# Sparse attention and sample attention cut in two and run in turns

## The chip, the cores and the metric

The kernel runs on one core of a Trainium2 chip. A core has TensorE (PE) for matrix products, VectorE (DVE), ScalarE (ACT), GpSimd (POOL) and SyncE (SP), which issues the transfers between the chip's main memory and the on-chip memory. The engines run side by side and wait for one another by semaphores. The metric is the time of one execution in microseconds on the device, as the median of several runs.

## The reference, cut to what matters

One layer is computed for a prompt of 1040 rows (16 of them learned) and for 8 sample sequences of 8 new rows, each with 1024 cached rows in pages of 128. Two attention branches stand beside each other. Only their sample part and the sparse prompt part matter here.

```python
oa = sweep_query_blocks(                       # prompt, branch A: sparse attention
    lambda q, q_i, w_i, qp: dsa_attend(q, q_i, w_i, qp, ka, va, ki, pos_p, top_k_p), (qa, qi, wi), pos_p)
...
oa_s = dsa_attend(qa_s, qi_s, wi_s, pos_s, ka_all, va_all, ki_all, kpos_s, top_k_s)   # samples, branch A
ob_s = stick_breaking_attend(qb_s, pos_s, kb_all, vb_all, kpos_s)                     # samples, branch B
```

`dsa_attend` is a softmax attention over the keys that an index score has chosen; `stick_breaking_attend` takes `exp(log_sigmoid(z) + sums of log_sigmoid(-z) from the end)` in place of a softmax. `ka_all` and the like are a sample's cached pages, gathered by a page table, with its 8 new rows behind them. Both branches have 8 heads of 64.

## The kernel before

The program is a row of blocks. At the end of a block all engines meet, and the next block begins when they have. The blocks that matter here are, in this order, the stick-breaking attention of the prompt (`stick`), the sparse attention of the prompt (`sparse`), the attention of the samples (`sample_attn`) and the merge of the branches (`merge`).

`sparse` goes through four pairs of heads in a hardware loop. A pair has a set-up, in which TensorE turns the rows of queries and keys over and ScalarE copies them out, and then nine tiles of query rows. For a tile, TensorE multiplies queries by keys, VectorE adds the mask and takes the maximum (L1432), ScalarE takes the exponential (L1396), VectorE divides (L1448), TensorE turns the weights over (L1337), ScalarE copies them out (L1406), TensorE multiplies by the values (L1348) and VectorE copies the result out (L1419). The tiles overlap, each engine working on another. SyncE stores a pair's output at its end (L1292), then loads the next pair's value rows (L1286), and loads the next query and key rows once this pair's are turned.

`sample_attn` works on units: a unit is two samples in one branch, so there are eight, with even ones in branch A (softmax) and odd ones in branch B (stick-breaking). A half is one sample of a unit; it has 8 pages of keys and 8 of values, 256 KB each. `SampleLoads` holds a ring of three halves of keys and three of values. `sparse` fills the ring in its own time (`load_ahead`): halves 0, 1, 2 of the keys in pairs 0, 1, 2 and of the values in pairs 1, 2, 3. In `sample_attn` SyncE refills a place in the ring once the half in it has been used. The page numbers are read into SyncE's registers first (L1512).

A unit on TensorE: it turns a page of keys over, four transpositions into one of two PSUM buffers (`turn`, L1650), which ScalarE and VectorE empty in turn (L1768, L1850); after four pages it multiplies (`score`, L1662); after both halves it turns the weights of the *previous* unit over and multiplies them by that unit's values (`turn_probs`, `weigh`: L1678, L1694). So unit u's weights are made while unit u + 1's keys are turned, and only the last unit has no other beside it. `sum_heads` (L1705) and `collect` close a unit two units later. A branch B unit gives ScalarE and VectorE more to do: logarithm, scan, difference (L1787 to L1801, L1879 to L1896).

Ahead of the first unit stands a set-up: GpSimd clears buffers and spreads the queries (L1625, L1631), TensorE turns queries and new keys over (L1712, L1717), ScalarE and VectorE copy them out. The order of the work on every engine is written out by hand; the numbers that the semaphores are compared with come from `base`, `page_group` and `prob_group`, which count the uses of the two PSUM buffers.

Of the kernel before, what the change touches and what calls it, by code (L numbers as in the profile page):

```python
# [40 lines left out]
P = 128  # L41
# [1184 lines left out]
def sparse(nc, ctx, proj, ident, q_rows, k_rows, rows_in, selection, out_t, loads):  # L1226
# [3 lines left out]
    def sb(name, shape, dt=F32):  # L1230
        return ctx.enter_context(nc.sbuf_tensor(f"sp_{name}", shape, dt, align_bytes=64))

    def sem(name):
        return nc.alloc_semaphore(f"sp_{name}")

    NS, NTB, R = 4, 2, 3
    DOTS = [(t, c, a, w, hh) for t in range(NT) for c, (a, w) in enumerate(chunks(key_width(t))) for hh in range(2)]
# [4 lines left out]
    v_rows = sb("v_rows", [P, NT, P])  # L1242
# [8 lines left out]
    dots = [ctx.enter_context(nc.psum_tensor(f"sp_dots{b}", [P, 512], F32)) for b in range(NS)]  # L1251
    turned = [ctx.enter_context(nc.psum_tensor(f"sp_turned{b}", [P, 4, P], F32)) for b in range(NTB)]
    o = [ctx.enter_context(nc.psum_tensor(f"sp_o{b}", [P, P], F32)) for b in range(2)]
    v_in = sem("v_in")
# [20 lines left out]
    with nc.Block() as block:  # L1275
        @block.sync
        def _(sp):
            stored.credit(sp)

            def load_rows(i):  # L1280
                sp.dma_start(q_rows[:], tiled[:, :, bass.ds(O_QA + P * i, P)]).then_inc(rows_in, 16)
                sp.dma_start(k_rows[:], tiled[:, :, bass.ds(O_KA + P * i, P)]).then_inc(rows_in, 16)

            def body(i, last):
                sp.wait_ge(used.sem, used.at(i, -1))
                sp.dma_start(v_rows[:], tiled[:, :, bass.ds(O_VA + P * i, P)]).then_inc(v_in, 16)  # L1286
                if not last:
# [4 lines left out]
                sp.dma_start(out_t[bass.ds(i, 1), :, 0:NP_ROWS].rearrange("a p n -> p (a n)"),  # L1292
                             o_all[:, 0:NP_ROWS]).then_inc(stored.sem, 16)
            def load_ahead(i):
                if i == 0:
                    sp.wait_ge(loads.numbers_in, 16)
                    numbers.extend(loads.page_numbers(sp, h) for h in range(2))
                    loads.load_rows(sp, loads.A)
                    loads.load_rows(sp, loads.B)
                    loads.load_masks(sp)  # L1300
                if i < 3:
                    loads.load_keys(sp, i, numbers[i % 2])
                if i >= 1:
                    loads.load_values(sp, i - 1, numbers[(i - 1) % 2])

            numbers = []
            loads.load_numbers(sp)
            for i in range(PAIRS):
                body(i, i == PAIRS - 1)
            sp.wait_ge(stored.sem, stored.at(PAIRS - 1, 0))  # L1310

        @block.tensor
        def _(pe):
# [38 lines left out]
            with pe.Fori(0, PAIRS) as i:  # L1352
                pe.wait_ge(rows_in, 32 * i + 32)
# [9 lines left out]
                for n in range(NT + 3):  # L1363
# [4 lines left out]
                    if n == 2:  # L1368
                        pe.wait_ge(v_in, 16 * i + 16)
# [4 lines left out]
        def _(act):  # L1374
# [3 lines left out]
            with act.Fori(0, PAIRS) as i:  # L1378
# [31 lines left out]
        def _(dve):  # L1410
            for x in (masked, lowest, parted, shared, o_out):
                x.credit(dve)
            with dve.Fori(0, PAIRS) as i:
# [113 lines left out]
def sample_attn(nc, ctx, loads, own2, spread, mine, strict, forbid, ident, out_ts, next_weights, next_place, next_in):  # L1527


    def sb(name, shape, dt=F32):  # L1530
        return ctx.enter_context(nc.sbuf_tensor(f"sa_{name}", shape, dt, align_bytes=64))

    def sem(name):
        return nc.alloc_semaphore(f"sa_{name}")
# [1165 lines left out]
```

## Time and profile before

| | us |
|---|---|
| median of 3 runs | 2394.51 (2391.71 to 2394.83) |
| the profiled execution, time | 2393.49 |
| its span, first to last instruction | 2391.5 |
| `sparse`, 931.14 to 1111.23 | 180.09 |
| `sample_attn`, 1111.23 to 1310.09 | 198.86 |

A stretch in the table of busy times further down begins and ends where TensorE goes from one pair or unit to the next: a unit begins with the first page that it turns over. The busy time of TensorE counts matmuls as they are modelled to end; PEclk is the mean clock that TensorE was granted, 1.00 being 2.4 GHz and 0.50 being 1.2 GHz. The DMA share is the mean busy share of the 16 DMA engines. In the timeline each row has its start, its duration, and in square brackets how long its engine had been idle and who released it; "issue" names nobody.

### The profile page before, as it was taken

To read this page: it belongs to the slowest core of one execution; us is meant where nothing else is said; L and a number is where in the kernel's file an instruction comes from. 1 tells how busy PE (TensorE), PEld (TensorE's weight loads), DVE (VectorE), ACT (ScalarE), POOL (GpSimd) and SP (SyncE) were. 2 spreads that over 40 slices of the span, in tenths; PEclk is the share of its full clock that TensorE was granted. 3 is DMA by queue.
4 is the path that set the end of the run, shared out by engine and by line. 5 is a ranking of instruction groups with operands and counts; after the bars stand their busy time and mean duration, and the time that the engine had idled before them with its cause. 6 is when DMAs were issued, how large, how long until landed. Compare 5 with 4: busy or idle time off the path is not lost. (4 is left out here: it accounts for less than half of the span.)

```text
span 2391.5 us, 36882 instructions
## 1 busy us (share of the span) xinstructions
PE 2142.7 (90%) x13337; PEld 1775.6 (74%) x13337; DVE 1444.0 (60%) x2439; ACT 766.1 (32%) x1421; POOL 182.6 (8%) x120
## 2 busy tenths in 40 slices
PE   4876999999997887887876989899999999999995
PEld 4833888888885555555554878689999999999994
DVE  4448967664587776654443543336656656666566
ACT  4046011111216776664433432222122122122122
POOL 0000000000007884001000000000000000000000
PEclk7988999999999898998998999999999999999997
DMA  4321222232223101540899532021011111111102
GB/s 152 100 50 53 88 84 84 84 119 83 84 69 91 40 29 47 168 163 22 313 356 330 180 116 95 0 75 53 26 53 50 29 53 37 41 53 33 46 21 88
DMA packets 186052, 218.73 MB, mean 91 GB/s; under 512 B 28828, under 2 KB 119324, under 8 KB 184796
## 3 DMA queue, kind: packets, MB, share of 16 engines
q1 hardware_dynamic: 185300, 217.20, 27.7%
q8 instruction: 65, 1.06, 0.2%
q14 instruction: 39, 0.32, 0.0%
q10 hardware_dynamic: 648, 0.15, 0.0%
HBM read 181.17 MB, written 36.13 MB: 91 GB/s over the span
## 5 line engine op out<-in xcount | busy, mean ns | idle before, releaser
L2434 DVE TENSOR_TENSOR x_all<-x_all,ff_down 128x512 f32<-128x512 f32 x396 | 269.9, 688 | 159.3 <-PE ff_down L2338 159.1
L2323 PE MATMUL ff_up<-m_hi,ff_up_hi 128*128 128x368 f32 x1056 | 348.2, 330 | 8.1 <-DVE ff_up_lo L2411 8.1
L2324 PE MATMUL ff_up<-m_lo,ff_up_hi 128*128 128x368 f32 x1056 | 349.0, 331 | 0.0
L2325 PE MATMUL ff_up<-m_hi,ff_up_lo 128*128 128x368 f32 x1056 | 347.3, 329 | 0.0
L419 PE MATMUL pr_acc<-pr_w_hi,h_hi 128*128 128x512 f32 x720 | 281.0, 390 | 16.3 <-DVE pr_w_lo L356 16.3
L420 PE MATMUL pr_acc<-pr_w_lo,h_hi 128*128 128x512 f32 x720 | 280.7, 390 | 0.0
L421 PE MATMUL pr_acc<-pr_w_hi,h_lo 128*128 128x512 f32 x720 | 280.6, 390 | 0.0
L819 DVE TENSOR_SCALAR_CACHE_REDUCE bi_flags<-scores,bi_thr 128x384 bf16<-128x384 f32 (+6 forms) x231 | 215.9, 992 | 1.2
L2323 PEld LDWEIGHTS ff_up<-m_hi,ff_up_hi 128*128 128x128 f32 x1056 | 198.8, 188 | 9.3 <-DVE ff_up_lo L2411 8.5
L2324 PEld LDWEIGHTS ff_up<-m_lo,ff_up_hi 128*128 128x128 f32 x1056 | 198.7, 188 | 0.8
L2325 PEld LDWEIGHTS ff_up<-m_hi,ff_up_lo 128*128 128x128 f32 x1056 | 198.8, 188 | 0.0
L1218 DVE TENSOR_TENSOR_SCAN st_rest<-st_rest 128x128 f32<-128x128 f32 (+8 forms) x72 | 154.4, 2200 | 49.4 <-ACT st_prob L1177 49.1
L339 ACT ACTIVATE pr_staged<-pr_acc 128x512 f32<-128x512 f32 x72 | 43.2, 600 | 398.7 <-PE pr_acc L421 398.7
L419 PEld LDWEIGHTS pr_acc<-pr_w_hi,h_hi 128*128 128x128 f32 x720 | 135.5, 188 | 44.5 <-DVE pr_w_lo L356 16.4
L1071 POOL TENSOR_TENSOR st_prob<-st_prob,st_rest 128x127 f32<-128x127 f32 (+8 forms) x72 | 164.9, 2320 | 27.8 <-DVE st_rest L1218 27.8
L2336 PE MATMUL ff_down<-ff_down_hi,ff_g_hi 128*128 128x512 f32 x396 | 155.1, 392 | 5.8 <-issue 5.8
L421 PEld LDWEIGHTS pr_acc<-pr_w_hi,h_lo 128*128 128x128 f32 x720 | 135.5, 188 | 28.3
L420 PEld LDWEIGHTS pr_acc<-pr_w_lo,h_hi 128*128 128x128 f32 x720 | 135.6, 188 | 28.1
L2338 PE MATMUL ff_down<-ff_down_hi,ff_g_lo 128*128 128x512 f32 x396 | 155.2, 392 | 0.0
L2337 PE MATMUL ff_down<-ff_down_lo,ff_g_hi 128*128 128x512 f32 x396 | 155.2, 392 | 0.0
L2365 ACT ACTIVATE ff_g_hi<-ff_g 128x1152 fp32r<-128x1152 f32 x22 | 25.7, 1169 | 293.3 <-DVE ff_g L2419 293.3
L356 DVE TENSOR_TENSOR pr_w_lo<-w_raw,pr_w_hi 128x2048 fp32r<-128x2048 f32 x20 | 44.9, 2287 | 119.7 <-ACT pr_w_hi L327 119.7
(273 smaller groups left out, 3572.6 us busy)
## 6 DMA issues: line engine op xcount, KB each, us to landing
out_proj<-pr_staged SPq DMA_DIRECT2D x90, 256.0 KB, 2.0
up_raw<-in_w_up SPq DMA_DIRECT2D x44, 512.0 KB, 4.9
w_raw<-in_w_in SPq DMA_DIRECT2D x10, 2048.0 KB, 8.1
sa_keys<-in_cache_k_a SPq DMA_DIRECT2D x64, 256.0 KB, 4.5
sa_values<-in_cache_v_a SPq DMA_DIRECT2D x64, 256.0 KB, 7.6
sa_keys<-in_cache_k_b SPq DMA_DIRECT2D x64, 256.0 KB, 6.5
sa_values<-in_cache_v_b SPq DMA_DIRECT2D x64, 256.0 KB, 5.5
ff_down_raw<-in_w_down SPq DMA_DIRECT2D x22, 512.0 KB, 3.5
```

What stands on the lines that cost most here:

```text
L419: pe.matmul(out, hi[:, c, at], w_hi[s][:, c, 0:width], start=c == 0, stop=False)
L420: pe.matmul(out, hi[:, c, at], w_lo[s][:, c, 0:width], start=False, stop=False)
L421: ins = pe.matmul(out, lo[:, c, at], w_hi[s][:, c, 0:width], start=False, stop=c == KC - 1)
L819: return dve.tensor_scalar(self.flags_of(j), self.of_tile(j), self.thr[:, j:j + 1], None, op, ALU.add, accum_out=self.count[:, j:j + 1])
L1071: pool.tensor_tensor(x, x, rest[g % R][hh][0:r, 1:w], ALU.mult).then_inc(weighed, 1)
L2323: pe.matmul(up[n][:], w, hi[:, c, at], start=c == 0, stop=False)
L2324: pe.matmul(up[n][:], w, lo[:, c, at], start=False, stop=False)
L2325: ins = pe.matmul(up[n][:], w_rest, hi[:, c, at], start=False, stop=c == KC - 1)
L2336: pe.matmul(down[n][:], g_hi[:, at], down_hi[:, cols], start=True, stop=False)
L2337: pe.matmul(down[n][:], g_hi[:, at], down_lo[:, cols], start=False, stop=False)
L2338: pe.matmul(down[n][:], g_lo[:, at], down_hi[:, cols], start=False, stop=True).then_inc(down_done, 1)
L2434: dve.tensor_tensor(at, at, down[n][:], ALU.add).then_inc(down_added.sem, 1)
```

## The change

`sparse` and `sample_attn` take the pairs or the units that they are to do, and each runs twice: pairs 0 and 1 (`sp`), units 0 to 3 (`sa`), pairs 2 and 3 (`sq`), units 4 to 7 (`sb`). Semaphores of `sa` and `sq` are cleared and given back ahead of `sb`. The ring of pages, its semaphores and the rows of queries, keys and values are shared by the halves. All of the first six ring places are filled in pairs 0 and 1. In `sa`, SyncE goes on beyond the eighth half and loads the keys of halves 8, 9 and 10; their values are loaded in pairs 2 and 3. The value rows of a pair are loaded at the end of the pair before it, across the block's end too. Within a sample block, TensorE turns the first four pages over ahead of the query set-up, and the set-up and its buffers are half as wide, for two units of a branch instead of four.

```diff
-def sparse(nc, ctx, proj, ident, q_rows, k_rows, rows_in, selection, out_t, loads):
+def sparse(nc, ctx, tag, pairs, proj, ident, q_rows, k_rows, rows_in, v_rows, v_in, selection, out_t, load_ahead):
...
+            if FIRST == 0:
+                load_values(0)
+            for i, p in enumerate(pairs):
+                if p + 1 < PAIRS:
                     sp.wait_ge(qk_turned.sem, qk_turned.at(i, 4))
-                    load_rows(i + 1)
-                load_ahead(i)
+                    load_rows(p + 1)
+                load_ahead(sp, p)
                 sp.wait_ge(o_out.sem, o_out.at(i, NT - 1))
...
+                if p + 1 < PAIRS:
+                    sp.wait_ge(used.sem, used.at(i, -1 + NT))
+                    load_values(p + 1)
+            sp.wait_ge(stored.sem, stored.at(COUNT - 1, 0))
...
-            with pe.Fori(0, PAIRS) as i:
-                pe.wait_ge(rows_in, 32 * i + 32)
+            with pe.Fori(0, COUNT) as i:
+                pe.wait_ge(rows_in, 32 * i + 32 * (FIRST + 1))
...
-def sample_attn(nc, ctx, loads, own2, spread, mine, strict, forbid, ident, out_ts, next_weights, next_place, next_in):
+def sample_attn(nc, ctx, tag, units, loads, own2, spread, mine, strict, forbid, ident, out_ts, load_next):
...
-    NU, RING, HALVES, IN_HALF = NB, loads.RING, loads.HALVES, loads.IN_HALF
+    NU, RING, IN_HALF = len(units), loads.RING, loads.IN_HALF
+    HALVES, FIRST, I0, NI = 2 * NU, 2 * units[0], units[0] // 2, NU // 2
+    LAST = FIRST + HALVES == loads.HALVES
...
     def page_group(h, j):
+        if h == 0 and j < 4:
+            return j
         return base(h // 2) + 8 * (h % 2) + j
...
             load_keys(RING)
             load_keys(RING + 1)
-            for h in range(RING + 2, HALVES):
-                load_keys(h)
-                load_values(h - 2)
-            load_values(HALVES - 2)
-            load_values(HALVES - 1)
+            for h in range(RING + 2, HALVES + RING):
+                if h < HALVES or not LAST:
+                    load_keys(h)
+                if h - 2 < HALVES:
+                    load_values(h - 2)
+            load_next(sp)
...
+            for j in range(4):
+                turn(0, j)
             pe.wait_ge(zeroed, 2)
             for b in range(2):
                 pe.wait_ge(widened, b + 1)
-                for i in range(NB // 2):
+                pe.wait_ge(emptied[b], 2)
+                for i in range(NI):
...
-                for j in range(4):
+                for j in range(4) if u else ():
                     turn(2 * u, j)
...
+            for h in (0,) if p == 0 else (1, 2):
+                loads.load_keys(sp, h, numbers[h % 2])
+                loads.load_values(sp, h, numbers[h % 2])
...
+            for h in (0,) if p == 2 else (1, 2):
+                loads.load_values(sp, SPLIT + h, numbers[h % 2])
...
+            sparse_pairs("sp", range(0, 2), load_first_samples)
+            with nc.cleanup_on_exit():
+                with ExitStack() as ctx:
+                    sample_attn(nc, ctx, "sa", range(0, SPLIT // 2), loads, *attn, lambda sp: None)
+                sparse_pairs("sq", range(2, PAIRS), load_more_values)
```

The order of TensorE's work is shown at two places. The first is the start of the sample block, from the end of the sparse block on; a row is a line of the program, the operation, the tile written and the tiles read, and how many in a row. `sa_soft` holds the spread queries, `sa_keys` the pages. Before:

```order
L1275 UNCONDITIONAL_BRANCH
L1642 UNCONDITIONAL_BRANCH
L1712 MATMUL sa_turned<-c_ident,sa_soft 128x128 x8
L1717 MATMUL sa_turned<-c_ident,sa_new_keys 128x64 x8
L1650 MATMUL sa_turned<-c_ident,sa_keys 128x128 x32
L1662 MATMUL sa_z<-sa_keys_t,sa_q_t_0 32x512 x4
L1650 MATMUL sa_turned<-c_ident,sa_keys 128x128 x16
L1662 MATMUL sa_z<-sa_keys_t,sa_q_t_0 32x512 x4
L1667 MATMUL sa_z<-sa_new_keys_t,sa_q_t_0 32x8 x4
L1650 MATMUL sa_turned<-c_ident,sa_keys 128x128 x16
L1662 MATMUL sa_z<-sa_keys_t,sa_q_t_1 32x512 x8
```

In the changed kernel, the same place:

```order
L1274 UNCONDITIONAL_BRANCH
L1640 UNCONDITIONAL_BRANCH
L1649 MATMUL sa_turned<-c_ident,sa_keys 128x128 x16
L1714 MATMUL sa_turned<-c_ident,sa_soft 128x128 x4
L1719 MATMUL sa_turned<-c_ident,sa_new_keys 128x64 x8
L1649 MATMUL sa_turned<-c_ident,sa_keys 128x128 x16
L1661 MATMUL sa_z<-sa_keys_t,sa_q_t_0 32x512 x4
L1649 MATMUL sa_turned<-c_ident,sa_keys 128x128 x16
L1661 MATMUL sa_z<-sa_keys_t,sa_q_t_0 32x512 x4
L1666 MATMUL sa_z<-sa_new_keys_t,sa_q_t_0 32x8 x4
L1649 MATMUL sa_turned<-c_ident,sa_keys 128x128 x16
L1661 MATMUL sa_z<-sa_keys_t,sa_q_t_1 32x512 x8
```

Sixteen transpositions, the first four pages, stand ahead of the set-up now; the query transpositions are four instead of eight, those of the new keys are the same eight.

The second place is behind the weighing of unit 2 (`sa_values`), when the scores of unit 3 are done. Before, the pages of unit 4 follow at once:

```order
L1694 MATMUL sa_z<-sa_values,sa_prob_t 32x128 x64
L1698 MATMUL sa_z<-sa_new_values,sa_prob_new_t 32x128 x4
L1650 MATMUL sa_turned<-c_ident,sa_keys 128x128 x16
L1705 MATMUL sa_z<-c_spread,sa_own 128x64
L1650 MATMUL sa_turned<-c_ident,sa_keys 128x128 x16
L1662 MATMUL sa_z<-sa_keys_t,sa_q_t_0 32x512 x4
L1650 MATMUL sa_turned<-c_ident,sa_keys 128x128 x16
L1662 MATMUL sa_z<-sa_keys_t,sa_q_t_0 32x512 x4
```

In the changed kernel the weights of unit 3 are turned over and weighed by themselves, and the block ends:

```order
L1693 MATMUL sa_z<-sa_values,sa_prob_t 32x128 x64
L1697 MATMUL sa_z<-sa_new_values,sa_prob_new_t 32x128 x4
L1704 MATMUL sa_z<-c_spread,sa_own 128x64
L1677 MATMUL sa_turned<-c_ident,sa_prob 128x128 x8
L1680 MATMUL sa_z<-c_ident,sa_prob_new 64x128
L1693 MATMUL sa_z<-sa_values,sa_prob_t 32x128 x64
L1697 MATMUL sa_z<-sa_new_values,sa_prob_new_t 32x128 x4
L1704 MATMUL sa_z<-c_spread,sa_own 128x64
L1586 UNCONDITIONAL_BRANCH
L1301 UNCONDITIONAL_BRANCH
L1341 UNCONDITIONAL_BRANCH
L1341 ISA
```

The weighing of unit 3 has moved from behind the keys of unit 4 to a place with no pages around it, and the next sparse block's loop (L1341) follows.

## Rows read from the trace of the kernel before

**Rows 1.** Busy time by stretch: us, busy (count) by engine, PEclk, DMA share, GB/s.
```profile
931.14:932.11 0.97, 0.00 (x0) 0.00 (x0) 0.00 (x0) 0.69 (x1) 0.00 (x0) 0.50 0.00 0
932.11:977.86 45.75, 39.07 (x349) 27.22 (x349) 28.26 (x104) 31.15 (x74) 0.00 (x0) 0.92 0.51 126
977.86:1020.47 42.61, 35.79 (x353) 24.75 (x349) 28.33 (x105) 29.70 (x73) 0.00 (x0) 1.00 0.48 153
1020.47:1063.95 43.48, 37.12 (x352) 25.38 (x349) 28.51 (x105) 30.06 (x73) 0.00 (x0) 0.96 0.46 150
...
1107.93:1111.23 3.30, 0.00 (x0) 0.00 (x0) 0.17 (x1) 0.00 (x1) 0.00 (x1) 0.81 0.39 161
1111.23:1135.87 24.64, 17.94 (x129) 11.58 (x129) 7.82 (x14) 7.11 (x12) 6.56 (x14) 0.75 0.12 31
1135.87:1155.87 20.00, 18.00 (x267) 12.50 (x258) 7.61 (x13) 7.87 (x14) 0.30 (x1) 1.00 0.73 259
1155.87:1177.92 22.05, 18.40 (x264) 12.76 (x260) 11.44 (x17) 8.57 (x15) 0.30 (x1) 1.00 1.05 386
1177.92:1198.10 20.18, 18.17 (x264) 12.77 (x260) 7.80 (x14) 7.98 (x15) 0.29 (x1) 1.00 0.85 297
1198.10:1270.28 72.18, 59.09 (x781) 40.59 (x777) 30.86 (x48) 25.12 (x45) 0.88 (x3) 0.93 1.01 362
1270.28:1290.68 20.40, 18.31 (x263) 12.77 (x259) 8.18 (x15) 10.11 (x17) 0.29 (x1) 1.00 0.87 309
1290.68:1310.09 19.41, 7.93 (x150) 6.68 (x149) 6.14 (x10) 2.44 (x6) 0.29 (x1) 0.77 0.89 333
```

**Rows 2.** Waits of TensorE in the sample stage: total us, times, longest.
```profile
PE sa_turned L1650 <- DMA sa_keys<-in_cache_k_a: 4.7, 2, 2.4
```

**Rows 3.** Timeline, start of the sample stage: start, us, engine, line, what [idle <-releaser].
```profile
1108.18 0.33 SPq L1292 DMA_DIRECT2D out_t_a<-sp_o_all  x1
...
1111.23 0.98 POOL L1625 MEMSET sa_q_t<- 128x512 f32 x2 [188.26 <-POOLq L1275]
...
1116.51 1.09 PE L1712 MATMUL sa_turned<-c_ident,sa_soft 128*128 128x128 f32 x4 [8.58 <-POOL sa_soft L1631]
...
1120.50 5.61 PE L1650 MATMUL sa_turned<-c_ident,sa_keys 128*128 128x128 f32 x28
...
1124.16 0.69 DVE L1850 COPY sa_keys_t<-sa_turned 128x512 f32<-128x512 f32 x1 [0.89 <-PE sa_turned L1650]
```

**Rows 4.** Timeline of TensorE, last weighing of the sample stage.
```profile
1305.72 0.27 PE L1694 MATMUL sa_z<-sa_values,sa_prob_t 128*32 128x128 f32 x1 [1.53 <-issue]
```

**Rows 5.** Timeline of SyncE at two seams: start, us, queue, line, what.
```profile
724.92 0.33 SPq L311 DMA_DIRECT2D out_proj<-pr_staged  x1
728.37 0.50 SPq L961 DMA_DIRECT2D sample_mask<-bi_flags  x1
...
927.94 0.34 SPq L1052 DMA_DIRECT2D out_t_b<-st_o_all  x1
931.14 0.29 SPq L1489 DMA_DIRECT2D sa_page_no<-in_pages  x1
```

**Rows 6.** DMA issues by line: count, KB each, median us to landing.
```profile
out_proj<-pr_staged SPq DMA_DIRECT2D x90, 256.0 KB, 2.0
...
out_t_b<-st_o_all SPq DMA_DIRECT2D x4, 520.0 KB, 2.8
```

**Rows 7.** Tile of the sparse outputs: its stores' landing.
```profile
DMA to landing us min/median/max: 2.6/3.1/3.2
```

**Rows 8.** Timeline of SyncE in pairs 0 and 1.
```profile
966.64 4.95 SPq L1517 DMA_DIRECT2D sa_keys<-in_cache_k_a  x8
...
987.53 3.72 SPq L1517 DMA_DIRECT2D sa_values<-in_cache_v_a  x8
```

**Rows 9.** Tile of the value rows: durations ns min/median/max, first and last start.
```profile
L1348 PE MATMUL sp_o<-sp_prob_t,sp_v_rows x720: 179/272/477, 943.3 to 1107.7; 128*64 128x128 f32 x144, 128*64 128x16 f32 x32, 16*64 16x16 f32 x4
...
DMA to landing us min/median/max: 4.1/4.9/5.0
```

More of the change, by code:

```diff
@@ L1250, in sparse @@
     o_all = sb("o_all", [P, ROWS])
[L1251 to L1254, printed above, removed]
+    dots = [ctx.enter_context(nc.psum_tensor(f"{tag}_dots{b}", [P, 512], F32)) for b in range(NS)]
+    turned = [ctx.enter_context(nc.psum_tensor(f"{tag}_turned{b}", [P, 4, P], F32)) for b in range(NTB)]
+    o = [ctx.enter_context(nc.psum_tensor(f"{tag}_o{b}", [P, P], F32)) for b in range(2)]
     qk_turned = Steps(sem("qk_turned"), 5)
@@ L1293, in body @@
                              o_all[:, 0:NP_ROWS]).then_inc(stored.sem, 16)
[L1294 to L1304, printed above, removed]
@@ L1569, in flat, with slot, loaded @@
         return z[b][:].rearrange("p a n -> p (a n)")[:, 0:SK]
+    def slot(h):
+        return (FIRST + h) % RING
+    def loaded(h):
+        return IN_HALF * ((FIRST + h) // RING + 1)
     def base(u):
@@ L1646, in turn @@
                 if j == 0:
[L1647 to L1648 removed]
+                    pe.wait_ge(keys_in[slot(h)], loaded(h))
+                if g >= 2:
+                    pe.wait_ge(emptied[g % 2], g // 2)
                 for p in range(PAIRS):
[L1650 removed]
+                    ins = pe.transpose(turned[g % 2][:, cols(p)], keys[slot(h)][:, j, cols(p)], ident[:])
                 ins.then_inc(turns[g % 2], 1)
@@ L1710, in _ @@
                 pe.wait_ge(widened, b + 1)
-                for i in range(NB // 2):
+                pe.wait_ge(emptied[b], 2)
+                for i in range(NI):
                     ins = pe.transpose(turned[b][:, cols(i)], q_wide[b][:, i, :, :].rearrange("p a d -> p (a d)"), ident[:])
@@ L2597, in program, with load_first_samples, load_more_values, sparse_pairs @@
         loads = SampleLoads(nc, load_scope, proj, caches, a["pages"], sample_mask)
-        with mask_scope, ExitStack() as ctx:
-            sparse(nc, ctx, proj, c["ident"], *sparse_rows, sparse_in, selection, out_ts[0], loads)
+        attn = c["own2"], c["spread"], c["mine"], c["strict"], c["forbid"], c["ident"], out_ts
+        def load_first_samples(sp, p):
+            if p == 0:
+                loads.load_numbers(sp)
+                sp.wait_ge(loads.numbers_in, 16)
+                loads.load_rows(sp, loads.A)
+                loads.load_rows(sp, loads.B)
+                loads.load_masks(sp)
+            numbers = [loads.page_numbers(sp, h) for h in range(2)]
+            for h in (0,) if p == 0 else (1, 2):
+                loads.load_keys(sp, h, numbers[h % 2])
+                loads.load_values(sp, h, numbers[h % 2])
+        def load_more_values(sp, p):
+            numbers = [loads.page_numbers(sp, h) for h in range(SPLIT, SPLIT + 2)]
+            for h in (0,) if p == 2 else (1, 2):
+                loads.load_values(sp, SPLIT + h, numbers[h % 2])
+        def sparse_pairs(tag, pairs, load_ahead):
+            with ExitStack() as ctx:
+                sparse(nc, ctx, tag, pairs, proj, c["ident"], *sparse_rows[0:2], sparse_in, sparse_rows[2], sparse_v_in,
+                       selection, out_ts[0], load_ahead)
+        SPLIT = NB
+        with mask_scope:
+            sparse_pairs("sp", range(0, 2), load_first_samples)
+            with nc.cleanup_on_exit():
+                with ExitStack() as ctx:
+                    sample_attn(nc, ctx, "sa", range(0, SPLIT // 2), loads, *attn, lambda sp: None)
+                sparse_pairs("sq", range(2, PAIRS), load_more_values)
         with nc.cleanup_on_exit():
```

110 lines of the change are left out of this document (55 added, 55 removed).

## The prediction, made before the changed kernel ran

> **What bounds the kernel now.** The chain of waits on the page is nearly empty here, so I read the stage by its stretches: first the table of busy times, cut where TensorE passes from one head pair or one unit to the next [rows 1]. A sparse pair takes 42.61 to 45.75 us. A sample unit takes 20.00 to 22.05 us, alternating between the unit that follows a softmax unit and the one that follows a stick-breaking unit, as long as its pages are there. The three units from 1198.10 to 1270.28 take 72.18 us, where the same three kinds earlier take 22.05 + 20.18 + 22.05 = 64.28: 7.90 us more. The transfers' share is 1.01 in that stretch, the clock 0.93 instead of 1.00. Second, the table of waits, for TensorE alone: the wait for pages is real but small, two waits of 4.7 us in all for one of the caches [rows 2]. Third, the timeline at the start of the sample stage [rows 3] and in its drain [rows 4]: these are the stretches in which TensorE does little. Of the 24.64 us of the first unit, 9.27 pass before the first page transposition; of the 19.41 us after the last weighing of unit 6, TensorE is busy for 7.93 [rows 1]. So units with their pages present are bound by TensorE with its two evacuating engines, three or four units by the transfers, and the two ends by a dependency chain.
>
> **What goes.** The ring of three key halves and three value halves is full at the start of the sample stage now, and no unit from 1135.87 to 1198.10 is longer than its kind. With the second half starting on a full ring too, units 4 to 6 become units 0 to 2 of a second half, and the 7.90 us go. What is late next there is the evacuation of the transposed pages, as in the earlier units.
>
> **The start of a sample stage.** TensorE now starts on four pages at once and comes to the query set-up after. Before: the block starts at 1111.23, the set-up's first transposition is at 1116.51, the first page at 1120.50, and the fourth page's copy ends at 1124.16 + 0.69 = 1124.85 [rows 3], 13.6 us after the start. After: about 0.4 us until TensorE begins, four pages as long as before (1124.85 − 1120.50 = 4.35), then the set-up (1120.50 − 1116.51 = 4.0) with half the query transpositions: about 8.8 to 9.1 us. GpSimd's preparation, 5.28 us before (1111.23 to 1116.51) and now with half the query tiles, ends under the pages. I take 4.5 us off, so a start of 24.64 − 4.5 = 20.14. Bounds: 0, if the set-up only moves behind and nothing overlaps, and 9.27, if all that stands ahead of the first page vanished; the value is nearest to the rows of the two pieces.
>
> **Sample side, sum.** A half is start, unit 1, unit 2, a last unit and a drain: 20.14 + 20.00 + 22.05 + 20.40 + 19.41 = 102.0 us [rows 1]. Two halves are 204.0. Before: 24.64 + 20.00 + 22.05 + 20.18 + 72.18 + 20.40 + 19.41 = 198.86. So +5.1 us: the second start and the second drain cost more than the vanished waits and the earlier pages give back. In the drain the last unit's own chain (log, sums from the end, power, turned, weighed, summed) has no next unit to lie beside, and splitting gives unit 3 such a drain too.
>
> **Sparse side, sum.** Pairs 0 and 1 run as before, pair 2 now starts a block.
> - Its entry: 0.97 us from the block's start to TensorE's first instruction [rows 1].
> - Its first pair: pair 0, after such an entry, takes 45.75 at a clock of 0.92, pair 2 in the loop 43.48; I take the 2.27 us. Bounds: 0 and 45.75 − 42.61 = 3.14.
> - One more exit, from TensorE's last product to the next block: 3.30 us, which is the last store's landing.
> - The value rows of pair 2 are now loaded behind the first half's last store. That store landed in 2.6 us at best and 3.1 in the middle [rows 7]; in the loop such a load follows it. I take 0.5, bounds 0 and 0.6.
> - The clearing of semaphores, with a barrier, between the second sparse half and the second sample half. The trace has one such seam: store at 724.92, next block at 728.37, 3.45 us with a landing of 2.0, so 1.45 behind it; a seam without it is 927.94 to 931.14, 3.20 with a landing of 2.8, so 0.4 behind it [rows 5, 6]. I take 1.0; bounds 0 and 1.45.
> Sum: 0.97 + 2.27 + 3.30 + 0.5 + 1.0 = 8.0 us.
>
> **Edits costed at nothing.** SyncE gets more to issue in fewer pairs. In pair 0, it is now done with the keys at 966.64 + 4.95 = 971.6 [rows 8]; eight value loads more (0.62 us each, as those) and the wait for the page table, moved behind the pair's rows (2.0 us, an estimate by the shortest landing in [rows 6]), bring it to 978.6, against the pair's end at 977.86. The store and the next pair's value rows are then up to 0.7 us late. The value rows land in 4.9 us, and TensorE first uses them at 943.3, 11.2 us into its pair [rows 9], so 5.6 us are in hand; beyond that it costs one for one. In pair 1 its last page issue ends at 987.53 + 3.72 = 991.25 [rows 8], and the pair ends at 1020.47: 29 us for 16 more issues (10 us) and a second reading of 16 page numbers. Nothing is queued behind these but the pair's store. In the first sample half the last three key loads are for the second half; the third is issued behind the last value load, where the branch weights stand now, with half their bytes, and the outputs' stores come behind it as they did. The stage that follows the second half starts as before.
>
> **Together.** +5.1 + 8.0 = +13.2 us on the profiled execution's 2393.49 us (its span, 2391.5, and 2.0 around it): 2406.7. The median of the runs shown, 2394.51, is 1.0 higher; I forecast 2407.
>
> **Rivals.**
> 1. *The transfers bound the whole sample stage.* Six halves of 2.1 MB, 12.6 MB, leave it, at 386 GB/s [rows 1] 32.6 us. Against that stand the 8.0 us on the sparse side, TensorE's idle part of a second drain (19.41 − 7.93 = 11.5) and of a second start (24.64 − 17.94 − 4.5 = 2.2): −10.9 us, 2382.6. For it: a share of 1.05 in 1155.87 to 1177.92 already. Against it: that unit has its pages, and its successor, with a share of 0.85, is back at 20.18. It decides from the point where units with a full ring run well under 20 us. The Trainium skill (Perfetto Trace Analysis, Optimization Strategy) says that where the contended engine changes between regimes, interleaving them may help; by that rule the result is this rival. The trace agrees that the regimes differ (share 0.46 in the third sparse pair, 1.01 later), but shows only 7.90 us to win. Chance 5%.
> 2. *Cheap seams.* The second entry has no slow first pair (−2.27), clearing and the load behind the store are free (−1.5), the start gains 6 instead of 4.5 twice (−3.0), and the stall of 1.53 us in the last weighing, for which no engine is named [rows 4], falls away once: +4.9, 2398.4. For it: set-up and pages can overlap. Against it: pair 0 shows the slow entry. Chance 15%, half of it under 4.8 us.
> 3. *The ring isn't full when the second half starts*, because the values of halves 8 to 10 or the keys issued in the first drain come late, and the 7.90 us stay: 2414.6. Against it: two pairs are 88 us for 6.3 MB of values. Chance 6%.
>
> **How the numbers follow.** The forecast has 74%; its own range, with the start's gain between 3 and 6 and the other bounds above, is 2401 to 2412. The range for 8 in 10 reaches to rivals 2 and 3: 2399 to 2414. What a measurement can tell from no change is 0.2%, 4.8 us. Slower: 74 + 6 + half of rival 2, with a little off for the forecast's own low edge: 0.85. Within: 0.10. Faster: 0.05.
>
> **What would show it.** In the changed profile: no waits of TensorE for pages in the second sample half, its units 20 to 22 us; TensorE's first page transposition within 1 us of a sample block's start and the first unit near 20 us; two drains of about 19 us; pair 2 about 45 us after an entry of 1 us; seams of 3 to 4.5 us. I am wrong if units with a full ring run under 20 us, if a drain is well under 19, or if the pages come late again.

## The result and the profile after

The changed kernel takes 2416.82 us (median of 4 runs, 2414.01 to 2419.15) against 2393.11 us for the kernel before (4 runs, 2390.83 to 2394.83): 23.7 us slower, a ratio of 1.0105, 95% interval 1.0092 to 1.0117. The forecast was slower by 13; the time lies above its range. The profiled execution took 2419.15 us, its span 2417.4. Of the twelve runs of a later version, the kernel with all three edits of order, one is of a slower kind (2578.83 us at a mean clock of 0.82 instead of 0.95); it is left out of that kernel's median, which would be 2399.76 with it.

The table of busy times by stretch of the changed kernel answers to [rows 1]; the cuts are the first product of a pair or block, the first page of a unit, and the last product of a block. The columns are as there.

```profile
938.07:983.78 45.71, 39.06 (x349) 27.18 (x349) 28.26 (x104) 31.06 (x74) 0.00 (x0) 0.92 0.44 115
983.78:1032.52 48.74, 37.58 (x351) 25.58 (x348) 28.51 (x105) 28.81 (x72) 0.00 (x0) 0.93 0.81 274
1032.52:1036.23 3.71, 0.00 (x0) 0.03 (x1) 0.17 (x1) 0.03 (x1) 0.04 (x1) 0.70 0.71 217
1036.23:1054.07 17.84, 16.59 (x124) 10.46 (x125) 7.56 (x14) 6.86 (x12) 4.26 (x10) 0.87 0.23 73
1054.07:1074.07 20.00, 18.00 (x267) 12.50 (x258) 7.61 (x13) 7.88 (x14) 0.30 (x1) 1.00 0.73 245
1074.07:1096.12 22.05, 18.40 (x264) 12.76 (x260) 11.44 (x17) 8.57 (x15) 0.30 (x1) 1.00 1.05 385
1096.12:1116.37 20.25, 18.24 (x263) 12.77 (x259) 8.19 (x15) 10.12 (x17) 0.29 (x1) 1.00 0.89 316
1116.37:1137.44 21.07, 10.53 (x149) 8.99 (x149) 6.15 (x10) 2.22 (x5) 0.29 (x1) 0.68 0.91 319
1137.44:1141.08 3.64, 0.00 (x1) 0.03 (x1) 0.00 (x0) 0.22 (x1) 0.00 (x0) 0.83 0.12 20
1141.08:1188.28 47.20, 42.27 (x349) 29.43 (x349) 28.33 (x104) 29.26 (x72) 0.00 (x0) 0.83 0.25 71
1188.28:1230.93 42.65, 35.85 (x351) 24.75 (x348) 28.32 (x105) 28.45 (x72) 0.00 (x0) 1.00 0.37 125
1230.93:1234.88 3.95, 0.01 (x2) 0.04 (x1) 0.17 (x1) 0.04 (x1) 0.04 (x1) 1.00 0.33 135
1234.88:1252.72 17.84, 15.94 (x125) 10.04 (x125) 7.56 (x14) 6.86 (x12) 4.25 (x10) 0.90 0.12 35
...
1316.59:1331.40 14.81, 7.78 (x150) 6.81 (x149) 6.14 (x10) 2.22 (x5) 0.30 (x1) 0.77 1.00 381
1331.40:1342.75 11.35, 0.01 (x1) 0.03 (x1) 2.50 (x3) 3.82 (x5) 0.00 (x0) 0.63 0.70 224
```

From the first sparse product to the first product of the stage that follows there are 404.68 us; in the kernel before it is 385.06 (932.14 to 1317.20). That is 19.6 of this execution's surplus. Another 6 us lie ahead of the sparse stage, in code that isn't touched (938.07 against 932.14), and are taken up below. (A *seam* is the stretch between the last product of one block and the first of the next; a *drain* is what follows the last unit's pages, its weights and sums alone; the *last product* is TensorE's last in the block.) Three stretches stand out. Pair 1 takes 48.74 us where [rows 1] has 42.61. The first half's drain, from 1116.37 to TensorE's last product, takes 21.07 us, the second half's 14.81. And the two starts, 17.84, are shorter than forecast.

TensorE's timeline in the changed kernel names what it waited for in the first two (start, duration, instruction, and in brackets the idle time and its releaser):

```profile
995.64 2.08 PE L1314 MATMUL sp_dots<-sp_k_t,sp_q_t 64*128 64x512 f32 x4 [4.80 <-DMA sp_v_rows<-out_proj]
...
1132.75 3.48 PE L1693 MATMUL sa_z<-sa_values,sa_prob_t 128*32 128x128 f32 x64 [3.49 <-DMA sa_values<-in_cache_v_b]
```

Neither wait was there before. The product that waits at 995.64 stands at 985.01 in the kernel before, without idle time, and the first product that reads the value rows comes 2.0 us after it; the last weighing (1299.92) had waited 0.68 us for VectorE:

```profile
985.01 1.13 PE L1325 MATMUL sp_dots<-sp_k_t,sp_q_t 64*128 64x512 f32 x4
...
987.02 0.44 PE L1348 MATMUL sp_o<-sp_prob_t,sp_v_rows 128*64 128x128 f32 x4
...
1299.92 4.27 PE L1694 MATMUL sa_z<-sa_values,sa_prob_t 128*32 128x128 f32 x126 [0.68 <-DVE sa_prob_t L1850]
```

Both loads are issued by SyncE. In the kernel before it issued the value rows of pair 1 and the last values at these times:

```profile
978.55 0.43 SPq L1286 DMA_DIRECT2D sp_v_rows<-out_proj  x1
...
1288.78 3.66 SPq L1517 DMA_DIRECT2D sa_values<-in_cache_v_b  x8
```

Its timeline in the changed kernel is:

```profile
943.16 0.97 SPq L1478 DMA_DIRECT2D sa_page_no<-in_pages  x1
947.93 5.93 SPq L1485 DMA_DIRECT2D sa_q_rows<-out_proj  x16
...
981.39 5.11 SPq L1506 DMA_DIRECT2D sa_values<-in_cache_v_a  x8
986.55 0.61 SPq L1294 DMA_DIRECT2D out_t_a<-sp_o_all  x1
987.21 0.42 SPq L1284 DMA_DIRECT2D sp_v_rows<-out_proj  x1
...
1108.19 4.38 SPq L1506 DMA_DIRECT2D sa_values<-in_cache_v_b  x8
1117.52 4.47 SPq L1506 DMA_DIRECT2D sa_keys<-in_cache_k_a  x8
1122.09 4.29 SPq L1506 DMA_DIRECT2D sa_values<-in_cache_v_b  x8
1126.47 4.68 SPq L1506 DMA_DIRECT2D sa_keys<-in_cache_k_b  x8
1131.21 0.42 SPq L1615 DMA_DIRECT2D out_t_a<-sa_all_out  x1
```

In pair 0 SyncE stands for 4.8 us at the page table, until 947.93. So the store, due at the pair's end (983.78), goes out 2.8 us late, the value rows of pair 1 at 987.21, and they take 8.4 us to land (about 995.6) behind two megabytes of values and the store, where [rows 9] has 4.9 behind the store alone. TensorE asks for them 7.06 us into the pair (995.64 − 4.80 − 983.78). In the drain, the values of half 7 (1122.09) stand behind a reading of page numbers (1112.57 to 1117.52) and the keys of half 9, which nobody needs for 100 us.

### The profile page after: what moved, and what is told of

Its sections match the earlier page's. It is cut to its first block and busy times, and to the rows that moved or that the text cites. A ratio compares the mean times of both kernels' runs of the same rounds, so it can differ in the third digit from the quotient of the medians.

```text
span 2417.4 us, 37167 instructions
## 1 busy us (share of the span) xinstructions
PE 2157.7 (89%) x13345; PEld 1787.1 (74%) x13345; DVE 1445.0 (60%) x2445; ACT 767.1 (32%) x1423; POOL 182.4 (8%) x126
## 5 line engine op out<-in xcount | busy, mean ns | idle before, releaser
L2374 ACT ACTIVATE ff_g_hi<-ff_g 128x1152 fp32r<-128x1152 f32 x22 | 25.7, 1168 | 293.4 <-DVE ff_g L2428 293.4
```

## The experiments

Theory: the forecast's seams and starts are about right, and what is missing is SyncE's order, in these two places. Rivals: the seams themselves cost more; or the changed program slows the stages ahead.

**The page table first.** SyncE asks for the table at the front of the first sparse half:

```
             if FIRST == 0:
+                load_ahead(sp, -1)
                 load_values(0)
...
-            if p == 0:
-                loads.load_numbers(sp)
+            if p < 0:
+                loads.load_numbers(sp)
+                return
+            if p == 0:
                 sp.wait_ge(loads.numbers_in, 16)
```

> One edit of the changed kernel: the load of the page table is issued by SyncE at the front of the first sparse half, not inside pair 0. Theory (SyncE loses 4.8 us in pair 0 waiting for the table, so pair 0's store and the value rows of pair 1 go out late): the query rows of the sample stage follow the pair's rows without a gap of 4.8 us, the value rows of pair 1 are issued near 982 us instead of 987.2, TensorE's wait of 4.80 us for them falls to 0 to 1 us, pair 1 takes 43 to 45 us instead of 48.7; 4 to 5 us less than the changed kernel, about 2412. Rival (the value rows come late because 4 MB of pages are queued ahead of them on the transfer engines): they still take 8 us to land, the wait stays above 3 us, 0 to 2 us less, 2415 to 2417. On the 6 us that the stages ahead of the sparse stage took longer in the changed kernel's profile: if they belong to the run, TensorE's first sparse instruction is near 932 us here, if to the changed program, near 938.

Measured: 2410.91 us (6 runs, 2407.56 to 2414.71), ratio to the kernel before 1.0068 (1.0055 to 1.008), 5.9 us less than the changed kernel, whose own runs spread by 5 us. TensorE's and SyncE's timelines of this kernel at the same place:

```profile
986.92 2.08 PE L1315 MATMUL sp_dots<-sp_k_t,sp_q_t 64*128 64x512 f32 x4 [1.94 <-DMA sp_v_rows<-out_proj]
```

```profile
978.24 0.33 SPq L1295 DMA_DIRECT2D out_t_a<-sp_o_all  x1
978.62 0.43 SPq L1284 DMA_DIRECT2D sp_v_rows<-out_proj  x1
```

The value rows now go out 0.7 us after the pair's end (977.92) instead of 3.4, and the wait falls from 4.80 to 1.94. The theory holds for the larger part. The rest is the rival's: 986.92 − 978.62 is still 8.3 us until TensorE goes on. The pair takes 46.32 us, and 44.4 without the wait: its mean clock is 0.93, not 1.00.

**The values of half 0 later as well.** Beside the table, the eight value loads of half 0 move from pair 0 to pair 1:

```
-            for h in (0,) if p == 0 else (1, 2):
-                loads.load_keys(sp, h, numbers[h % 2])
-                loads.load_values(sp, h, numbers[h % 2])
+            for h in (0,) if p == 0 else (1, 2):
+                loads.load_keys(sp, h, numbers[h % 2])
+            for h in () if p == 0 else (0, 1, 2):
+                loads.load_values(sp, h, numbers[h % 2])
```

> The changed kernel with two edits: the page table is asked for first, as in the kernel with that edit alone (2410.91 us, TensorE still waiting 1.94 us for pair 1's value rows, pair 1 at 46.32 us and a clock of 0.93), and the eight value loads of half 0 are moved from pair 0 to pair 1. Theory (what was left came from the eight value loads ahead of the store and of the value rows, and the wait also takes the clock down from 1.00 to 0.93 for the rest of the pair): no wait, pair 1 at 42.6 to 43 us and a clock of 0.98 to 1.00, 3 to 4 us less than with the first edit, 2407. Rival 1 (the clock of pair 1 is low for another reason): the wait goes, the pair takes 44 to 44.5 us, 2409. Rival 2 (the first sample half then finds its values late): the wait moves into its units, 2410 to 2412.

Measured: 2407.98 us (5 runs, 2406.89 to 2408.79), ratio 1.0058 (1.0045 to 1.0071), 2.9 us less again. No wait is left in pair 1, which takes 43.66 us at a clock of 0.96 here, between the theory's 43 and the 44 of rival 1, and 42.69 at 1.00 in the kernel with all edits below. With the wait taken off, the pair had 43.9 us in the changed kernel and 44.4 with the table first. So the wait costs 0.3 to 1.7 us beside its own length, by which of the two pairs without a wait one compares with. In slices of 3 us the clock goes down to 0.54, 0.50 and 0.82 in the changed kernel, from the middle of the wait on; but it goes down to 0.74 and 0.69 here too, at the same place and without a wait. How much of the difference is the wait's is not shown.

**Values 7 ahead of the next keys.** In the first sample half the last value load goes ahead of the keys of halves 9 and 10:

```
-            for h in range(RING + 2, HALVES + RING):
+            for h in range(RING + 2, HALVES + 1):
                 if h < HALVES or not LAST:
                     load_keys(h)
-                if h - 2 < HALVES:
-                    load_values(h - 2)
+                load_values(h - 2)
+            load_values(HALVES - 1)
+            if not LAST:
+                load_keys(HALVES + 1)
+                load_keys(HALVES + 2)
```

> One edit of the changed kernel: in the first sample half SyncE issues the values of half 7 ahead of the keys of halves 9 and 10. Theory (the last weighing waits 3.49 us because its values are queued behind keys that the second half needs 100 us later): the wait goes, the first drain takes about 21 us instead of 24.7, units and the second half unchanged; 3 to 4 us less than the changed kernel, about 2413. Rival (values 7 wait for their buffer, freed only by the weighing of half 4, or for transfers already under way): a wait of 2 us or more stays, under 2 us are won, 2415 to 2417.

Measured: 2415.56 us (5 runs, 2412.93 to 2418.78), ratio 1.0088 (1.0075 to 1.0101): 1.3 us less, within what repeats differ by. SyncE's timeline of this kernel, and then TensorE's first row of the next block:

```profile
1129.00 0.70 SPq L1618 DMA_DIRECT2D out_t_a<-sa_all_out  x1
1129.75 0.87 SPq L1618 DMA_DIRECT2D out_t_b<-sa_all_out  x1
```

```profile
1137.22 1.08 PE L1350 MATMUL sq_dots<-c_ident,sp_q_rows 128*128 128x128 f32 x4 [9.71 <-issue]
```

The wait for values is gone, and TensorE's last product ends at 1127.50, 35.08 us after the last unit's first page instead of 41.32. But the stores come behind the keys, land 5.5 and 5.9 us after their issue, and the next block starts 9.7 us after the last product instead of 3.64. What the weighing won, the stores lost: neither theory had that, and the median tells it as no gain.

**The keys of halves 9 and 10 in pair 3.** They leave the first sample half altogether:

```
-                if h < HALVES or not LAST:
+                if h < HALVES or h == HALVES and not LAST:
                     load_keys(h)
...
             for h in (0,) if p == 2 else (1, 2):
+                if h:
+                    loads.load_keys(sp, SPLIT + h, numbers[h % 2])
                 loads.load_values(sp, SPLIT + h, numbers[h % 2])
```

> One edit of the changed kernel: the keys of halves 9 and 10 are asked for in pair 3, beside the values of the same halves, and not in the first sample half. Theory (these loads stand ahead of values 7 and of the first half's output stores, on SyncE and on the transfer engines; with values 7 alone put ahead of them the wait of 3.49 us went, and the next block then began 9.72 us after TensorE's last product instead of 3.64, since the stores came behind the keys): now both go, from the last weighing to the first product of pair 2 about 18.5 to 20 us instead of 24.7, pairs 2 and 3 and the second half as they are, 5 to 6 us less than the changed kernel, about 2411. Rival (the key loads then come too late for the second half, or hold up pair 3's own rows): TensorE waits for pages in the second half or pair 3 takes over 44 us, 2415 or more.

Measured: 2408.14 us (5 runs, 2402.39 to 2415.31), ratio 1.0053 (1.004 to 1.0066), 8.7 us less than the changed kernel, more than expected, with runs wide apart; the profiled one is the slowest of them, and like the changed kernel's it has its first sparse product late, at 938.88. The trace has the 5.9 us that the theory wanted: the last unit and drain 35.38 instead of 41.32 us, the next block 3.64 us after it, pair 3 at 42.64, no wait for pages in the second half. The rival is out.

**All three edits of SyncE's order.** The table first, the values of half 0 in pair 1, the keys of halves 9 and 10 in pair 3.

> The changed kernel with all three edits of SyncE's order: page table first, values of half 0 in pair 1, keys of halves 9 and 10 in pair 3. Theory (what the prediction missed is SyncE's order alone, in two places that don't touch each other): the gains add, 5.9 for the table as measured, 3 to 4 for the values, 5 to 6 for the keys, so 14 to 16 us less than the changed kernel, 2401 to 2403; what is left over the kernel before, 8 to 10 us, is the seams. Rival (part of the prediction's miss is not SyncE's but the seams'): about 2407 or more.

Measured: 2399.35 us (11 runs, 2394.92 to 2405.86), ratio 1.0028 (1.0019 to 1.0037), 17.5 us less than the changed kernel, a little below the expected 2401 to 2403; 5.9 + 2.9 + 8.7 is 17.5, so the gains add, though the runs of one kernel lie 2 to 13 us apart and the match to the tenth is chance. Its table of busy times by stretch:

```profile
932.32:976.71 44.39, 37.69 (x348) 26.46 (x348) 28.18 (x104) 30.60 (x74) 0.00 (x0) 0.95 0.47 131
976.71:1019.40 42.69, 35.87 (x352) 24.76 (x348) 28.32 (x105) 28.40 (x72) 0.00 (x0) 1.00 0.88 299
1019.40:1023.17 3.77, 0.00 (x1) 0.03 (x1) 0.17 (x1) 0.04 (x1) 0.04 (x1) 0.89 0.74 226
1023.17:1062.20 39.03, 36.21 (x381) 24.39 (x381) 15.17 (x27) 14.71 (x26) 4.54 (x11) 0.88 0.49 160
1062.20:1084.25 22.05, 18.41 (x263) 12.76 (x259) 11.44 (x17) 8.56 (x15) 0.29 (x1) 1.00 1.05 385
1084.25:1118.84 34.59, 25.53 (x412) 19.09 (x408) 14.34 (x24) 12.32 (x22) 0.59 (x2) 0.90 0.72 256
1118.84:1122.44 3.60, 0.01 (x1) 0.03 (x1) 0.00 (x0) 0.22 (x1) 0.00 (x0) 0.84 0.12 18
1122.44:1167.93 45.49, 40.57 (x348) 27.83 (x349) 28.33 (x104) 29.15 (x72) 0.00 (x0) 0.86 0.25 74
1167.93:1210.58 42.65, 35.85 (x352) 24.75 (x348) 28.32 (x105) 28.40 (x72) 0.00 (x0) 1.00 0.64 223
1210.58:1214.54 3.96, 0.00 (x0) 0.03 (x1) 0.18 (x1) 0.04 (x1) 0.04 (x1) 0.86 0.33 134
1214.54:1254.97 40.43, 37.60 (x382) 24.80 (x382) 15.17 (x27) 14.72 (x26) 4.54 (x11) 0.84 0.47 150
1254.97:1278.52 23.55, 18.70 (x263) 12.85 (x260) 11.44 (x17) 8.56 (x15) 0.29 (x1) 1.00 1.04 383
1278.52:1313.22 34.70, 25.70 (x409) 19.27 (x408) 14.32 (x24) 12.32 (x22) 0.59 (x2) 0.90 0.76 284
1313.22:1324.36 11.14, 0.01 (x1) 0.03 (x1) 2.50 (x3) 3.81 (x5) 0.00 (x0) 0.62 0.67 204
```

392.04 us in all, 7.0 over the 385.06 of the kernel before, about what the medians say (6.4). Against the changed kernel's 404.68 it is 12.6 less, not 17.5. The four pairs take 175.22 us, against 45.72 + 42.61 + 43.48 + 43.98 = 175.79 before: a second entry costs nothing in this sum. The pair after an entry is slow (45.49, clock 0.86), the one behind it quicker (42.65, clock 1.00, where pair 3 took 43.98 in the loop).

**The sparse split alone.** Two blocks of two pairs in a row, loads by pair as before (that edit isn't shown), the sample stage whole with its first pages early.

```
             sparse_pairs("sp", range(0, 2), load_first_samples)
             with nc.cleanup_on_exit():
-                with ExitStack() as ctx:
-                    sample_attn(nc, ctx, "sa", range(0, SPLIT // 2), ...)
-                sparse_pairs("sq", range(2, PAIRS), load_more_values)
+                sparse_pairs("sq", range(2, PAIRS), load_first_samples)
...
-                    sample_attn(nc, ctx, "sb", range(SPLIT // 2, NB), ...)
+                    sample_attn(nc, ctx, "sb", range(0, NB), ...)
```

> The sparse side's split by itself: two blocks of two pairs one behind the other, SyncE's loads by pair as in the kernel before, the sample stage whole, its first pages ahead of the set-up (2391.41 us without the split). Theory (the prediction's sum for one more sparse entry and exit): 8.0 us more, 2399. Rival 1 (entry and exit are short, as in the changed kernel's trace, 3.6 to 3.9 us between the last product and the next first one, and only the slow first pair comes to it, 1.7 to 2 us): 5.5 to 6 us more, 2397. Rival 2 (no slow first pair when the next block follows within 4 us): 4 us more, 2395.

Measured: 2395.12 us (11 runs, 2392.41 to 2400.94), ratio 1.0009 (1.0000 to 1.0017), 3.7 us more than without the split. Its stretches, the two pairs' blocks and what lies between:

```profile
934.19:978.61 44.42, 37.71 (x348) 26.47 (x348) 28.19 (x104) 30.59 (x74) 0.00 (x0) 0.95 0.48 130
978.61:1022.27 43.66, 37.22 (x352) 25.25 (x348) 28.51 (x105) 28.78 (x72) 0.00 (x0) 0.96 0.46 149
1022.27:1027.57 5.30, 0.00 (x0) 0.03 (x1) 0.17 (x1) 0.00 (x0) 0.00 (x0) 0.94 0.72 212
1027.57:1072.61 45.04, 38.50 (x349) 26.86 (x349) 28.24 (x104) 28.99 (x72) 0.00 (x0) 0.93 0.36 121
1072.61:1115.25 42.64, 35.85 (x352) 24.75 (x348) 28.32 (x105) 28.41 (x72) 0.00 (x0) 1.00 0.22 76
```

The four pairs take 175.76 us, what they take in the kernel without the split too (931.11 to 1106.87; to the hundredth by chance). In place the seam costs its 5.30 us and 0.5 at the exit; 2.3 us come back from the sample stage to the merge's first product, and TensorE's waits for pages shrink, from 9.1 us without the split to 5.5. So the forecast's 8.0 is refuted, and no slow first pair counts; the median is rival 2's, but by the part that comes back, for the seam itself is longer than its 4 us.

**The early pages alone.** No split: four pairs, eight units, loads as before (that edit isn't shown).

```
-            sparse_pairs("sp", range(0, 2), load_first_samples)
-            with nc.cleanup_on_exit():
...
+            sparse_pairs("sp", range(0, PAIRS), load_first_samples)
...
-                    sample_attn(nc, ctx, "sb", range(SPLIT // 2, NB), ...)
+                    sample_attn(nc, ctx, "sb", range(0, NB), ...)
```

> The changed kernel without its split: four head pairs, then eight units, SyncE's loads as in the kernel before; only the first pages are turned ahead of the query set-up. Theory (the set-up and the pages lie beside each other now): from the last sparse product to the second unit 21 to 22 us instead of 27.9, the waits of units 4 to 6 (7.9 us) stay or grow by a little as the ring is asked for earlier, 5 to 6.4 us less than the kernel before, about 2387 to 2389. Rival 1 (the transfers bound the stage, what the start gives is given back as longer waits for pages): units 4 to 6 take 12 to 14 us more than their kinds, total within 2 us of the kernel before, 2391 to 2395. Rival 2 (the prediction's size, 4.5 us): 2389 to 2390.

Measured: 2391.41 us (11 runs, 2388.6 to 2392.99) against 2393.46 (17 runs), ratio 0.9989 (0.998 to 0.9998): 2.05 us faster than the kernel before, the only version that beats both, and by little. TensorE's timeline at its start:

```profile
1110.20 3.88 PE L1650 MATMUL sb_turned<-c_ident,sa_keys 128*128 128x128 f32 x16 [3.33 <-PEq L1274]
1115.40 1.09 PE L1715 MATMUL sb_turned<-c_ident,sb_soft 128*128 128x128 f32 x4 [1.33 <-POOL sb_soft L1630]
```

From the last sparse product to the second unit it is 25.05 us instead of 27.94 [rows 1]: 2.9 won, not 6.4. I had read 6.4 off the changed kernel, whose halves set up half the queries each. With all of them TensorE waits 1.33 us for GpSimd, and runs at a clock of 0.50 for the first 12 us, against 7 in the kernel before. The time lies in rival 1's range, but not by its mechanism: the waits for one cache's keys grow from 4.7 [rows 2] to 6.6 us, yet units 4 to 6 take 72.54 us (1194.15 to 1266.69) against 72.18, so hardly any of the start's gain is given back. The start itself won less than theory and rival 2 had.

**The split alone.** The changed kernel, with the first four pages of each half after the set-up; the evacuating engines follow suit.

```
-            for j in range(4):
-                turn(0, j)
             pe.wait_ge(zeroed, 2)
...
-                for j in range(4) if u else ():
+                for j in range(4):
                     turn(2 * u, j)
```

> The changed kernel with the split alone: each sample half begins with the query set-up and turns its first pages after it, as the kernel before. Theory (each of the two starts won 6.4 us by the order of set-up and pages): both starts take 6 to 7 us longer than in the changed kernel, nothing else moves, 12 to 13 us more than it, about 2429, so the split alone costs 36 us against the kernel before. Rival (the starts are shorter because a half sets up half the queries, and the order of the two is worth little): under 5 us more than the changed kernel, below 2422. If the 6 us ahead of the sparse stage come from the split program, its first sparse instruction on TensorE is near 938 us here as well and near 932 in the kernel without the split.

Measured: 2420.08 us (4 runs, 2419.09 to 2421.76), ratio 1.0106 (1.0091 to 1.012): 3.3 us more than the changed kernel. By the medians the theory's 12 to 13 falls and the rival stands. The traces put it between the two: from the last product to the second unit both starts take 25.8 and 26.0 us here, against 21.6 and 21.8 in the changed kernel, 4.2 more each, and the stretch from the first sparse product to the merge stage 412.24 against 404.68. TensorE's first sparse instruction is at 932.32 here, with the split, against 938.07, which is why the two profiled times lie closer (2420.52 and 2419.15 us).

**The same where SyncE holds nothing up.** The kernel with all three edits of order, its pages after the set-up.

> The kernel with all three edits of SyncE's order (2399.76 us), with the first pages turned after the query set-up, as in the kernel before: what the order of set-up and pages is worth, over two starts, where SyncE holds nothing up. Theory 1 (the prediction's 4.5 us for a start): 9 us more, 2409. Theory 2 (part of a start is run at half the clock either way, so that its gain is smaller: 2.05 us for the whole set-up with one start, 3.3 us for two in the changed kernel): 3 to 5 us more, 2403 to 2405. Theory 3 (nothing): 2400 to 2401.

Measured: 2407.39 us (6 runs, 2406.1 to 2408.65), ratio 1.005 (1.0035 to 1.0066), 8.0 us more than with the pages first, 4.0 for a start: between theory 1 and theory 2. In the traces the pages ahead of the set-up shorten what lies between the last product and the second unit from 25.7 us (7.45 + 18.27) to anything from 21.6 (3.71 + 17.84) to 24.4 (3.96 + 20.42), by how long the clock stays at 0.50 after the seam (about 4 us in the first case, 12 in the second).

**The changed kernel once more.**

> The changed kernel once more, unaltered, since every gain above is a difference to it. In its first profile the stages ahead of the sparse stage, whose code is not touched, ended 6 us later than in the kernel before (TensorE's first sparse product at 938.07 instead of 932.14 us). Theory (that belongs to the run: eight other kernels stand between 931.1 and 934.2, one at 938.9, with the split and without): median 2414 to 2418, the first sparse product anywhere between 931 and 939, the stretch from there to the first product of the merge stage again 404 to 407 us against 385.06 before. Rival (the split program itself delays those stages): the first sparse product at 938 or later again.

Measured: 2416.85 us (5 runs, 2410.3 to 2418.12), ratio 1.0087 (1.0068 to 1.0106). In its profile the first sparse product is at 932.39, the stretch to the merge stage takes 401.75 us, less than the 404 to 407 expected. The two waits are there again, 5.87 us for the value rows and 4.47 for the values. So the 6 us ahead of the sparse stage in the first profile are not in every run of the changed kernel; of the twelve profiles two have them. But this profile is of the fastest of its five runs (2410.30 us) and the first was of the slowest of its four (2419.15): how many of the other runs have them isn't known.

## Why the prediction was wrong

The direction was right, by the mechanisms named; the size was not.

| | predicted | changed kernel | order mended |
|---|---|---|---|
| first page to second unit | 19.7, 19.7 | 17.84, 17.84 | 19.03, 20.42 |
| page waits of units 4 to 6 | gone | gone | gone |
| third unit of a half | 22.05, 22.05 | 22.05, 23.65 | 22.05, 23.55 |
| last unit and drain, to the last product | 36.9, 36.9 | 41.32, 35.03 | 34.59, 34.70 |
| last product to the next block's first, three seams | 3.7, 3.9, 4.7 | 3.71, 3.64, 3.95 | 3.77, 3.60, 3.96 |
| four pairs | 178.6 | 184.30 | 175.22 |

(36.9 is 20.40 and the 16.45 from 1290.68 to 1307.13, TensorE's last product in the stage before; 3.7, 3.9 and 4.7 are the prediction's exits and entries in the same cut.)

*The step that failed is "Edits costed at nothing".* It priced SyncE's longer list at nothing. Mending that list gives 17.5 us back by the medians; by the traces, from the first sparse product to the merge stage, 12.6 against the changed kernel's first profile and 9.7 against its second. Three readings in it are wrong, and a fourth is incomplete. First, the wait for the page table was put at 2.0 us, from the shortest landing in [rows 6]; it took 4.8, as the table is now asked for right behind two loads of 576 KB each; asked for first, it holds nobody up. I had moved the wait in SyncE's list and left its transfer in an empty queue. Second, the value rows were given 11.2 us, from their first use [rows 9]; but that is pair 0's, and in the program TensorE's wait for them stands ahead of a product that doesn't read them, 7.06 us into pair 1. In the kernel before that product came 6.5 us after SyncE's issue (985.01 − 978.55), so with a landing of 4.9 us only 1.6 were in hand there. Third, they were given that landing of 4.9 us, which is one behind the store alone; behind the values and the store it was 8.4. So 5.6 us in hand were 7.06 − 3.4 − 8.4 = −4.8. Last, "In the first sample half the last three key loads are for the second half; the third is issued behind the last value load" was correct, but I costed the third alone: the second stands ahead of that load, with a reading of the page numbers (4.95 + 4.47 us), and before, the last values went out 2 us after the weighing that freed them had begun (1288.78 and 1286.79).

*The seams were half right.* Entry, exit and clearing came out as worked out, 11.3 us for the three gaps against 12.3. The 2.27 for a slow first pair is mostly made good: the first pair of a block is slow in every profile (44.4 to 47.2 us at clocks of 0.83 to 0.96), but the pair behind it, which I had left at its time in the loop, is quicker (42.6 at 1.00, 43.6 at 0.96, where pair 3 took 43.98). Pairs 2 and 3 together take 87.46 us before, 88.14 in the kernel with the order mended and 87.7 to 89.9 in all ten profiles with a second entry. The value rows behind the store, 0.5, don't show. The two drains are 2.2 us shorter each than before, 1.53 of it the stall of [rows 4], which is in neither of them; a like stall, 1.2 us that name no engine, now stands at the end of the second half's third unit.

*The start was right on the average*: 4.5 us fits the two starts of the kernel with the order mended (19.7 in the mean). But they are 19.03 and 20.42, and 17.84 in the changed kernel, by how long the clock stays at 0.50; no term of the sum had that, so the fit is in part luck. The 7.90 us went, as said.

So with SyncE's order mended, the time is nearest to rival 2, cheap seams (2398.4 forecast, 2399.35 measured), and three of its four terms show: a slow first pair that hardly counts in the sum, cheap seams, and the stall gone, in both drains; the start's gain of 6 us doesn't (4.4 in the mean). My forecast of 13.2 was 6.8 too high in its seams, pairs and drains, and, by the medians, 17.5 too low in the order. Rival 1, the transfers as the bound of the whole stage, is out: with full rings the units stay at 20.00 and 22.05. The Trainium skill (Perfetto Trace Analysis, Optimization Strategy) says that where the most-contended engine changes over time, interleaving the regimes may help. Here it gave nothing: what it could hide was 7.9 us, and the seams, the second start and the second drain cost 6.4 more than that. Rival 3 is out too, as no wait for pages is left in the second half.

What isn't settled: why the clock comes back 4 us after one seam and 12 after another of the same kernel; and where 5 to 8 of the 17.5 us lie, which the medians show and the traces from the sparse stage on don't (of the 8.7 that the moved keys gave, the trace has 5.9). A part may be the 6 us ahead of the sparse stage, if the changed kernel's other runs have them more often than those of the mended one; no run shows that.

## What to carry to other kernels

When work moves to another place in an issuing engine's list, write out that engine's list around it in order, with each wait and each landing as it is behind its new neighbours, down to the last entry that somebody needs; a load needed soon behind one needed late is the first thing to look for. Take a reader's due time from where its wait stands, not from the first instruction that reads. And mend one place, then look where the end went: putting the values ahead only moved the delay to the stores behind the keys.

## What the runs showed that I had not expected

A pair with a wait of 4.80 us in it ran at a mean clock of 0.93 instead of 0.96 to 1.00, so that it lost 0.3 to 1.3 us beside the wait. The same four sparse pairs, cut by a seam of 5.30 us or not, take 175.76 us in sum. And a 64 KB store, which lands in 1.8 us at the end of the changed kernel's first half, takes 5.9 us where the keys of halves 9 and 10 were issued just ahead of it.
